# A gated delta rule prepared two heads ahead, its rates beside the first projection, and a residual kept on chip

## The diff under test

- The residual h of the first block stays where it is in SBUF; the normed x goes to a new tile above it, and the store and the load go. The context is loaded at the start. Squares of h and of the context are taken in one pass with one Ln and one Exp. The delta output is cleared by GpSimd instead of VectorE.
- The gate rows of the modulation (`gated`) are made after the rates projection instead of before the norms.
- Rates: both directions at once on 40 rows instead of 8 rows twice, in five steps that stand between the projections and convolutions of head 0.
- The preparation of a head is cut in two. The early part (`conv`, `square`, `unit`, `tokens`) of head h+2 stands beside the chunk steps of head h; the late part (`open`, `gram`, `eliminate`) of head h+1 and the projections of head h+2 stand beside the solving of head h. The early part waits for four marks of head h and not for its end.
- The tail keys (`k_tail`) are weighed by ScalarE instead of GpSimd.
- `INVERSE_BEFORE`, which places the inverse in the DMA queue, gets a second definition; the old one stands below it in the file and is the one in force.

```diff
+INVERSE_BEFORE = {(("head", h + 3), 0): h for h in range(DN - 3)}
+INVERSE_BEFORE.update({(("fourier_in",), n): DN - 3 + n for n in range(3)})
...
 INVERSE_BEFORE = {(("head", h + 2), 0): h for h in range(DN - 2)}
 INVERSE_BEFORE.update({(("fourier_in",), 0): DN - 2, (("fourier_in",), 1): DN - 1})
...
-    store_residual(k, "mid", DEPTH - 1)
-    ac.wait_ge(*k.at("h_stored", "mid"))
...
+def inputs_scalar(k, s):
+    ac, t = k.ac, k.t
+    for mark in k.ends(("ffn", DEPTH - 1)):
+        ac.wait_ge(*mark)
+    for i in range(NC_CTX):
+        ac.dma_start(s["ctx"][:, i, :], t["ctx"][i * P:(i + 1) * P, :]).then_inc(*k.up(f"ctx_in_{i}", i, step=16))
+    ac.dma_start(s["gain_final"][:, :], t["k_final"].to_broadcast([P, D])).then_inc(*k.up("gain_final_in", 0, step=16))
+    squares, junk, count = s["final"]["squares"], s["final"]["junk"], NC_X + NC_CTX
+    for i in range(count):
+        if i >= NC_X:
+            ac.wait_ge(*k.at(f"ctx_in_{i - NC_X}", i - NC_X))
+        ac.wait_ge(*k.now("squared"))
+        source = k.h[:, 1 + i, :] if i < NC_X else s["ctx"][:, i - NC_X, :]
+        ac.activation(junk[:, :], source, ACT.Square, accum_out=squares[:, i:i + 1]).then_inc(*k.up("squared"))
+    ac.wait_ge(*k.now("squared"))
+    ac.activation(squares[:, 0:count], squares[:, 0:count], ACT.Ln, scale=1.0 / D, bias=k.eps).then_inc(*k.up("squared"))
+    ac.wait_ge(*k.now("squared"))
+    ac.activation(squares[:, 0:count], squares[:, 0:count], ACT.Exp, scale=-0.5).then_inc(*k.up("rms_rate", "final"))
+    k.up_key("rms_rate", "ctx")
+    norm_scalar(k, s["norm_ctx"])
+    norm_scalar(k, s["norm_mix"])
+    for i in range(NC_X):
+        ac.dma_start(t["scratch_h"][META + i * P:META + (i + 1) * P, :], s["x"][:, i, :]).then_inc(*k.up("h_stored", step=16))
+    k.up_key("h_stored", "x")
+    k.leave("inputs", "scalar")
+
+
...
+    columns_vector(k)
...
-        ve.scalar_tensor_tensor(out=x[:, i, :], in0=x[:, i, :], scalar=s["final"]["squares"][:, i:i + 1],
+        ve.scalar_tensor_tensor(out=x[:, i, :], in0=k.h[:, 1 + i, :], scalar=s["final"]["squares"][:, i:i + 1],
                                 in1=s["gain_final"][:, :], op0=ALU.mult, op1=ALU.mult).then_inc(*k.up("x_normed", i))
...
+def inputs_pool(k, s):
+    for mark in k.ends(("ffn", DEPTH - 1)):
+        k.po.wait_ge(*mark)
+    k.po.memset(s["o"][:, :, :], 0.0).then_inc(*k.up("o_cleared", 0))
...
+def rate_scalar(k, s, h, step):
+
+    ac, c = k.ac, k.c
+    g, w, tail, cum, beta = (s[x][BOTH, :] for x in ("log_decay", "softplus", "tails", "cum", "beta"))
+    if step == 0:
+        ac.wait_ge(*k.full(("piece", k.index[("ab",), 0])))
+        ac.activation(beta, rates_source(k, 0), ACT.Sigmoid).then_inc(*k.up("rates_act", "beta"))
+    if step == 1:
+        ac.wait_ge(*k.at("rates", "least"))
+        ac.activation(w, w, ACT.Exp).then_inc(*k.up("rates_act"))
+        ac.wait_ge(*k.now("rates_act"))
+        ac.activation(w, w, ACT.Ln, bias=c["one"][BOTH, :]).then_inc(*k.up("rates_act", "softplus"))
+    if step == 2:
+        ac.wait_ge(*k.at("rates", "tails"))
+        ac.activation(g, cum, ACT.Exp).then_inc(*k.up("rates_act", "grown"))
+        ac.activation(tail, tail, ACT.Exp).then_inc(*k.up("rates_act", "tails"))
+
+
...
+def rate_tensor(k, s, h, step):
+    if step != 4:
+        return
+    pe = k.pe
+    pe.wait_ge(*k.at("rates", "minus"))
+    pe.wait_ge(*k.at("rates_act", "tails"))
+    for x, kinds in enumerate(((s["beta"], s["tails"]), (s["log_decay"], s["cum"]))):
+        out = ("columns", x)
+        for mark in k.open(out, k.turn("main", range(8))):
+            pe.wait_ge(*mark)
+        for kind, rows in enumerate(kinds):
+            for n in range(NCH):
+                at = (kind * NCH + n) * (32 + DN)
+                ins = pe.transpose(k.view(out, P, at, at + 32 + DN), rows[BOTH, n * P:(n + 1) * P], k.c["ident"][BOTH, BOTH])
+        ins.then_inc(*k.filled(out))
+
+
+def first_units():
+
+    yield [("rate", 0, 0), ("rate", 0, 1)]
+    yield from ([("project", 0, x)] for x in range(3))
+    for x, step in enumerate((2, 3, 4)):
+        yield [("conv", 0, x)]
+        yield [("rate", 0, step)]
+    yield from list(early_units(0))[3:]
+
+
+def early_units(h):
 
     if h < DN:
-        yield [("clear", h, 0), ("clear", h, 1)]
         yield from ([("conv", h, x)] for x in range(3))
         for x in range(2):
             yield [("square", h, x)]
             yield [("unit", h, x)]
         yield from ([("tokens", h, x)] for x in (1, 2))
-        for d in range(2):
-            yield [("open", h, d)]
-            yield [("gram", h, d)]
+
+
+def late_units(h):
+
+    if h < DN:
+        yield [("clear", h, 0), ("clear", h, 1), ("open", h, 0)]
+        yield [("gram", h, 0)]
+        yield [("open", h, 1)]
+        yield [("gram", h, 1)]
         yield [("eliminate", h, 0)]
-    if h + 1 < DN:
-        for x in range(3):
-            yield [("project", h + 1, x)]
-            yield from ([] for _ in range(2))
+
+
+def projected_units(h):
+    if h < DN:
+        yield from ([("project", h, x)] for x in range(3))
+
+
+def prepare_units(h):
+
+
+    before = list(late_units(h + 1)) + list(projected_units(h + 2))
+    yield from before
+    yield from ([] for _ in range(SOLVED - len(before)))
+    yield from early_units(h + 2)
+
+
+SOLVED = 3 * (len(LEVELS) - FIRST_LEVEL) + 2
 
...
 def delta_turns():
-    for x in range(3):
-        yield ("project", 0, x)
-    yield from (x for unit in prepare_units(0) for x in unit)
+    yield from (x for unit in first_units() for x in unit)
+    second = list(projected_units(1)) + list(early_units(1))
+    yield from (x for unit in alternate(late_units(0), iter(second)) for x in unit)
     for h in range(DN):
-        streams = [direction_units(h, d) for d in range(2)] + [prepare_units(h + 1)]
+        streams = [direction_units(h, d) for d in range(2)] + [prepare_units(h)]
         yield from (x for unit in alternate(*streams) for x in unit)
+
+
+def head_left(k, h):
+
+    return [mark for d in range(2) for mark in (k.at("sides", h, d), k.at("tails", h, d), k.full((h, d, "qk")),
+                                                k.at("opened", h, d, "qh"))]
 
...
-        for d in range(2) if h >= 2 else ():
-            for mark in k.ends(("direction", h - 2, d)):
-                ve.wait_ge(*mark)
+        for mark in head_left(k, h - 2) if h >= 2 else ():
+            ve.wait_ge(*mark)
...
 def solve_scalar(k, s, h, d):
+    ac, b, head = k.ac, set_of(s, h, d), s["heads"][h % 2]
     key = (h, d, "w")
-    k.ac.wait_ge(*k.full(key))
-    k.ac.activation(set_of(s, h, d)["t"][:, :], k.view(key, P, 0, T2), ACT.Copy).then_inc(*k.read(key))
-
-
-def solve_pool(k, s, h, d):
-    po, b, head = k.po, set_of(s, h, d), s["heads"][h % 2]
-    po.wait_ge(*k.full((h, d, "w")))
+    ac.wait_ge(*k.full(key))
+    ac.activation(b["t"][:, :], k.view(key, P, 0, T2), ACT.Copy).then_inc(*k.read(key))
     for n in range(NCH):
         x = span_of(n)
-        ins = po.tensor_scalar(b["tail"][:, x], head["ktok"][:, x], s["column"][:, d, TAIL, n, h:h + 1], None, ALU.mult)
+        ins = ac.activation(b["tail"][:, x], head["ktok"][:, x], ACT.Copy, scale=s["column"][:, d, TAIL, n, h:h + 1])
     ins.then_inc(*k.up("tails", h, d))
...
     s = k.second
+    inputs_pool(k, s)
     delta_pool(k, s)
...
     s = k.second
-    modulations_tensor(k, s)
     inputs_tensor(k, s)
     rates_tensor(k, s)
+    modulations_tensor(k, s)
     delta_tensor(k, s)
```

More of the change, by code:

```diff
@@ L60, with first_token, tiles_of, halves_of_layer @@
 HALVES = [(0, HALF), (HALF, L)]
+def first_token(l):
+    return META if l == DEPTH - 1 else 0
+def tiles_of(l):
+    return TILES[1:] if first_token(l) else TILES
+def halves_of_layer(l):
+    a = first_token(l)
+    middle = (a + L) // 2
+    return [(a, middle), (middle, L)]
+TWO = [(0, 512), (512, T2)]
+BQ, BK, AV, BV, CV, TOKW = 0, 256, 384, 512, 640, 768
+DI, DG = 0, 256
+SHIFT1, SCALE1, GATE1, SHIFT2, SCALE2, GATE2 = range(6)
+ADAS, ADA_PARTS, UPS = 12, 4, D_FF // MIX
+BETA, TAIL, MINUS_BE, GC = range(4)
+INCLUSIVE = 2 * len(LEVELS) + 1
+GATES, GATES_EARLY = 4 * KD, 20
+FILL_BANKS = (6, 7)
+GATES_IN = 4
+BLOCK = 16
+BLOCKS = P // BLOCK
+FIRST_LEVEL = LEVELS.index(BLOCK)
+INVERSE_BEFORE = {(("head", h + 3), 0): h for h in range(DN - 3)}
+INVERSE_BEFORE.update({(("fourier_in",), n): DN - 3 + n for n in range(3)})
 def first_token(l):
@@ L2472, in delta_layout @@
     sp.top, sp.end = rest
+    top = sp.top
+    for name in ("log_decay", "softplus", "tails", "restart"):
+        s[name] = sp.take(f"rates_{name}", [32 + DN, T2])
+    s["rate"] = sp.take("rate", [32 + DN, 1])
+    sp.top = top
     for two in s["begun"]:
@@ L2519, in rates_tensor, with rates_source @@
     k.user_of[i] = key
-    out = ("columns",)
-    for mark in k.open(out, k.turn("main", range(8))):
-        pe.wait_ge(*mark)
-    for d in range(2):
[L2524 to L2539, removed]
+def rates_source(k, first):
```

(56 more changed lines are left out.)

117 lines of the change are left out of this document (40 added, 77 removed).

## The computation

```python
x = rms_norm(x, ln_final)                      # the first block's end
hc = modulate(rms_norm_2(ctx, norm_pre_mix), csh1, csc1)
hx = modulate(rms_norm_2(x, norm_pre_mix), sh1, sc1)
...
qkv = silu(dwconv1d(p[..., OFF_Q:OFF_Z], conv_qkv))
q = l2norm(q) * (DN_HEAD_DIM ** -0.5)
k = l2norm(k)
beta = sigmoid(p[..., OFF_B:OFF_A])
g = -exp(a_log) * softplus(a + dt_bias)
...
l_mat = where(lower_strict, bc[..., :, None] * kk * decay, 0.0)
sol = triangular_solve(l_mat, rhs, left_side=True, lower=True, unit_diagonal=True)
u, w = sol[..., :dv], sol[..., dv:]
k_tail = kc * exp(g_last[..., None] - gc)[..., None]
q_head = qc * exp(gc)[..., None]
def step(s, xs):
    q_h, qk_i, u_i, w_i, k_t, gl = xs
    v_new = u_i - w_i @ s
    o = q_h @ s + qk_i @ v_new
    s = s * exp(gl) + k_t.T @ v_new
    return s, o
```

## The kernel as it stood

| | |
|---|---|
| time, median of 3 runs | 4669.47 us (4664.44 to 4671.52) |
| profiled execution | 4670.68 us |
| span of its trace | 4669.2 us, granted TensorE clock 0.864 |
| TensorE matmul | 3883.7 us busy, 83% |
| VectorE | 1552.2 us, 33% |
| ScalarE | 1368.8 us, 29% |
| GpSimd | 1284.7 us, 28% |
| h stored to landed (`scratch_h<-h`) | x16, 5.7 us |
| h read back (`h<-scratch_h`) | x12, 4.9 us |

### One profiled run, no edit

How to read it: one execution, slowest core, us unless ns; L and a number is a source line. 1 busy time by engine, 2 the same in 40 slices (tenths; PEclk the granted TensorE clock), 3 DMA queues, 4 the chain that set the end, 5 groups by cost and what they waited for, 6 DMA issues and landing times. The chain is left out here.

```text
span 4669.2 us, 53085 instructions
## 1 busy us (share of the span) xinstructions
PE 3883.7 (83%) x21979; PEld 3246.5 (70%) x21979; DVE 1552.2 (33%) x2556; ACT 1368.8 (29%) x2298; POOL 1284.7 (28%) x1170
## 2 busy tenths in 40 slices
PE   5689878878999778987868997479999879796998
PEld 4467677767997657776858996257677764675776
DVE  1333324543420143324542321333334321214541
ACT  3222332233221322333243221333333320323222
POOL 3111112144543311112144542012232120433543
PEclk9777788888999878798978998668898879897999
DMA  5011111152432301111152433100001002231222
GB/s 178 19 39 35 35 55 44 45 164 78 135 127 77 97 21 41 41 60 43 52 155 99 136 127 104 42 23 19 21 20 32 10 17 66 81 99 46 94 90 77
DMA packets 142055, 320.35 MB, mean 69 GB/s; under 512 B 48118, under 2 KB 59766, under 8 KB 141558
## 3 DMA queue, kind: packets, MB, share of 16 engines
q1 hardware_dynamic: 122160, 278.72, 19.1%
q10 hardware_dynamic: 19654, 38.23, 2.4%
HBM read 287.68 MB, written 33.52 MB: 69 GB/s over the span
## 5 line engine op out<-in xcount | busy, mean ns | idle before, releaser
L228 POOL TENSOR_TENSOR weights_lo<-weights,weights_hi 128x1024 fp32r<-128x1024 f32 (+1 forms) x422 | 904.5, 2144 | 2317.0 <-ACT weights_hi L225 2317.0
L219 PE MATMUL psum<-uT_hi,weights_hi 128*128 128x264 f32 (+1 forms) x2816 | 871.4, 309 | 47.8 <-issue 20.4
L219 PE MATMUL psum<-uT_hi,weights_lo 128*128 128x264 f32 (+1 forms) x2816 | 852.0, 303 | 0.0
L219 PE MATMUL psum<-uT_lo,weights_hi 128*128 128x264 f32 (+1 forms) x2816 | 850.3, 302 | 0.0
L225 ACT ACTIVATE weights_hi<-weights 128x1024 fp32r<-128x1024 f32 (+1 forms) x422 | 404.5, 959 | 1106.3 <-PE psum L219 759.4
L219 PEld LDWEIGHTS psum<-uT_hi,weights_hi 128*128 128x128 f32 x2816 | 592.0, 210 | 84.4 <-issue 53.3
L219 PEld LDWEIGHTS psum<-uT_hi,weights_lo 128*128 128x128 f32 x2816 | 590.8, 210 | 0.0
L219 PEld LDWEIGHTS psum<-uT_lo,weights_hi 128*128 128x128 f32 x2816 | 589.2, 209 | 0.0
L219 PE MATMUL psum<-hT,weights 128*128 128x512 f32 (+1 forms) x736 | 267.3, 522 | 6.9 <-DVE hT L228 5.8
L219 PE MATMUL psum<-weights_hi,middle_hi 128*128 128x512 f32 (+1 forms) x572 | 225.6, 394 | 9.7 <-POOL middle_lo L228 9.7
L219 PEld LDWEIGHTS psum<-hT,weights 128*128 128x128 f32 x736 | 140.6, 194 | 124.5 <-issue 116.9
(11 more groups left out here) (422 smaller groups left out, 6859.2 us busy)
## 6 DMA issues: line engine op xcount, KB each, us to landing
weights<-in_stream SPq DMA_DIRECT2D x443, 512.0 KB, 3.6
scratch_gate<-yT SPq DMA_DIRECT2D x32, 264.0 KB, 2.2
gate<-scratch_gate SPq DMA_DIRECT2D x32, 264.0 KB, 3.5
scratch_h<-h ACTq DMA_DIRECT2D x16, 512.0 KB, 5.7
weights<-in_stream SPq DMA_DIRECT2D x64, 128.0 KB, 2.9
scratch_gate<-yT SPq DMA_DIRECT2D x32, 256.0 KB, 2.1
gate<-scratch_gate SPq DMA_DIRECT2D x32, 256.0 KB, 3.4
h<-scratch_h ACTq DMA_DIRECT2D x12, 512.0 KB, 4.9
```

Source lines behind the costliest of these rows:

```text
L219: return self.engine.matmul(*a, **k) if self.engine else SILENT
L228: return self.engine.tensor_tensor(*a, **k) if self.engine else SILENT
```

## A guess before measuring

The prediction took TensorE to bound the heads, and chains of other engines and DMAs the part ahead of them. Its terms, 30 + 15 + 18 = 63 us off, gave 4606 us, between 4570 and 4640.

## Timing with the edit

The kernel needs nearly the same time, 0.28% more.

The changed kernel took 4687.36 us (median of 13 runs, 4672.38 to 4699.12), the kernel before 4673.01 us in 13 runs of the same sessions (4654.4 to 4685.15). The ratio is 1.0028, with a 95% interval of 1.0015 to 1.0042: about 0.3% slower. The profiled execution took 4683.8 us.

The account below looks back on a forecast made before the run.

Parts of the forecast that it names:

- Step 1: Ahead of the first context transpose: squares begin when the last residual is added, so transposes start near 2902, 30 us less.
- Step 2: Rates and first heads: head 0's projection beside the rates, 30 us, against some 15 us before the first flip; net 15 off.
- Step 3: Heads: length chain beside the chunk steps, projections as filler for the solving; 2 to 3 us per head off, 18 in all.
- The way to the other side: Heads: chunk steps starve behind convolutions and squares, clock low, 9 us more per head, 63 over seven; 4687 us; slower 0.04.
- The rival: Heads: ScalarE's 12 tail-key weighings per head delay the first chunk steps; named with the experiments, no chance given.

## Afterwards

### Why the prediction was wrong

The forecast was 4606 us, 63 us below the 4669 of before, from three terms: 30 us off at the start, 15 off for the rates and the first heads, 18 off in the heads. The kernel came out 0.3% slower (4687.36 us against 4673.01, ratio 1.0028, 1.0015 to 1.0042). By the marks of the two traces the terms measured 32 us off, 4 us on and 43 us on. The step that failed most is that of the heads; in the second the cost was half of what it came to.

**The main cause.** The change puts the preparation of head h+2 up to the token transposes beside the chunk steps of head h. The unit lengths in it are a chain over ScalarE, TensorE, ScalarE twice and VectorE, and the chunk steps are a chain over TensorE, ScalarE and VectorE. Each engine works its list in order, so links of one chain wait for links of the other: a state update whose product was in PSUM by 3402.77 us started at 3406.35 behind the scaling of q, and the next chunk matmul at 3410.14 behind the second length's matmuls. The head period, from one flip of the inverse (the transposes that open a head's solving) to the next, went from 95.4 to 109.1 us. With the old order of the units and everything else changed, it was 96.7 us and the kernel took 4625.61 us, 0.9% faster than before: the order of the units makes the change slow. With the chain of the lengths left out, the two orders differed by 3.9 us per head instead of 12.4, and by 7.4 us in the whole time (4574.81 against 4567.43) instead of 61.8: two thirds of the loss per head are this chain. With the squares, lengths and token transposes back beside the solving, three turns behind the flip, and only the convolutions left beside the chunk steps, the period was 99.1 us and the kernel took 4665.21 us.

The Trainium skill, PSUM — Partial Sum Buffer, section "Engine vs sequencer instructions", states that the queues of ScalarE, VectorE and GpSimd are strictly first in, first out and that matmuls start in program order. The trace agrees: the update at 3406.35 waited for nothing of its own for about 3.6 us and started behind the scaling that its list has ahead of it.

**The clock.** Of 13.8 us per head, 5.4 are the same matmuls at a lower granted clock (0.84 over five heads for 0.89), 8.4 are idle TensorE. The clock was 0.94 in a stretch of 8 us in which TensorE was busy for 3.67, and 0.50, the lower of its two levels (1.2 GHz), in the next, busy for 3.24. Chunk matmuls then took 0.64 us a pair for 0.39. When the chain stood right behind the flip, the same fall hit the matmuls that grow the inverse, 5.22 us for 2.8, the clock over five heads was 0.78 and the period 119.5 us: the place of a stall decides which matmuls pay for it.

**Step 1, the start: right.** I had taken 30 us off for the residual kept in SBUF and the merged norm. From the end of the first block's last matmul to the first context transpose it was 46.2 us before and 13.7 after, 32.5 less. The squares began at 2888.58 us, 6.3 before the 2894.84 at which ScalarE had the stored residual in the kernel before; I had said some 6.

**Step 2, rates and first heads: the gain near, the cost too small by half.** I had taken 30 us off for rates beside the projection of head 0, less 15 for the projection and early part of head 1 ahead of the first flip, most of which was to lie hidden in the wait for the first inverse. With the old order of the units and the rest as changed, the stretch from the first transpose to the first flip was 162.5 us against 188.1 before, so the gain was 25.6 us. The cost was 29.3 us (191.8 against 162.5). The projections do not lie in the wait for the inverse; they delay the inverse itself, because two of head 1's three projections stand between the gram matrices of head 0's two directions, and GpSimd needs the blocks of both. In the trace of the changed kernel the blocks of the first direction go out at 3030.44 us, those of the second only at 3057.97, behind 22.8 us of projections (10.49 and 12.28); with the old order they go out at 3023.45 and 3030.09. The inverse comes at 3084.71 instead of 3054.62, 30.1 us later, which is the whole cost. The chain of head 1's lengths holds TensorE idle for 10.57 and 4.41 us there, but inside the wait for the inverse: with that chain left out the order cost 28.3 us ahead of the first flip, almost the same. The timeline of the changed kernel ahead of its first flip:

```profile
3030.44 3.62 SPq L287 DMA_DIRECT2D scratch_blocks<-delta_lt  x8
...
3043.34 12.28 PE L251 MATMUL psum<-hT,weights 128*128 128x512 f32 x32
...
3057.97 3.61 SPq L287 DMA_DIRECT2D scratch_blocks<-delta_lt  x8
...
3068.42 2.08 PE L251 MATMUL psum<-head_square,ones 128*128 128x512 f32 x2 [10.57 <-ACT head_square L257]
...
3084.71 0.30 SPq L287 DMA_DIRECT2D scratch_inverse<-delta_inverse  x1
```

The rates seem to have gained more by being done once than by their place, though no run separates the two: before, the second direction's pass began on VectorE 17.2 us behind the first's (2989.91 and 2972.73), and that pass is gone, while in the changed kernel the second part of the rates starts only at 2979.82 us, after all three projections, since it is listed behind them.

**Step 3, the heads: wrong in sign; this is the step that failed.** I took 2 to 3 us per head off, 18 in all, because TensorE's stall for the squares may shrink beside the chunk steps. The same passage said that the chunk steps lose their filler and wait behind convolutions and tail keys, but the sum gave this no price, and the crossing of the two chains none either. From the first flip to the Fourier part, which follows the heads, the kernel took 43.3 us longer. TensorE's waits in the kernel after, 3207 to 3753 us (total us, times, longest):

```profile
PE psum L251 <- ACT head_square L257: 31.8, 10, 4.2
PE psum L254 <- issue: 20.8, 5, 4.2
PE psum L251 <- ACT delta_new L257: 17.8, 10, 2.4
PE psum L251 <- ACT delta_t L257: 7.8, 5, 1.6
```

Two rows of the kernel before, in its own five heads:

```profile
PE psum L219 <- ACT head_square L225: 29.2, 10, 4.1
PE psum L219 <- ACT delta_new L225: 1.0, 6, 0.2
```

The stall for the squares did not shrink: 31.8 us in five heads for 29.2. Three waits came to it. The largest, 20.8 us under `issue`, is that of the token transposes, which need the scaled keys: the profile names no releaser, but in the timeline they start at 3417.89, right behind the scaling by the length that ends at 3417.79. The kernel before has no such wait; there the token transposes stand between growth products. The 17.8 us are for `delta_new`, ScalarE's copy in a chunk step. They are 17.8 with the lengths left out as well, so they are not the chain's: one such copy, whose product was done by 3391.61, starts at 3393.66 behind a SiLU that had waited for VectorE's convolution. The 7.8 are for a copy that stands with the tail keys. Beside the solving the chain cost 7.4 us per head (96.7 with it, 89.3 without), beside the chunk steps 15.9 (109.1 and 93.2).

**The way to the other side** was named with its size: the chunk steps starve behind convolutions and squares, 9 us more per head over seven heads, 4687 us. The direction and the place came true; that 4687 was met within 1 us is luck. The loss was 13.8 us per head in five heads and 13.0 in the first, but the last two heads, which have no early part beside them, were 29.3 and 9.2 us shorter than before (20.35 of the 29.3 are a wait for the eighth head's inverse that is gone), so that the heads together lost 43 us and not 63, and the start had gained 28 us by the first flip and not 45. A slower kernel had been given a chance of 0.04. The lost filler, the 28 us of projections per head, is not what made the chunk steps slow: with nothing beside them they took 17.9 us in the seventh head, TensorE idle for 3.0, and 42.7 us in the third with the early part beside them.

**The rival.** The move of the tail keys to ScalarE is not the cause. With them back on GpSimd the kernel took 4700.48 us (ratio to before 1.0062, 1.0036 to 1.0087), with 109.9 us per head: GpSimd needed 6.97 us for both directions, and the first chunk step and the first convolution waited for that.

**What stays open.** The remaining 3.9 us per head between the orders without the chain: in the trace of the new order without it VectorE is busy 7.68 of 8 us with convolutions in front of state updates, and with convolutions there and the chain elsewhere the period was 2.4 us above the old order. The chunk steps of one head, from the first matmul to the next flip, took 42.7 us in the new order with the whole early part, 25.2 us without the lengths, and 17.9 in the seventh head with nothing beside them. That points to the convolutions and away from the missing projections, but the convolutions were not moved alone. The 29.3 us ahead of the first flip are read from the timelines; no run moved the projections of head 1 behind the second gram matrix and left the rest.

### What to carry to other kernels

Two serial chains that cross the same in-order engines are a poor pair to alternate unit by unit: links of one wait for links of the other, which busy times don't show. Here the chain of the lengths cost 15.9 us per head beside the chunk steps and 7.4 beside the solving. Work that needs mainly one engine and whose result nobody waits for soon (the projections) is a better filler for a serial chain, and a second chain is better placed beside the stretch with the most independent matmuls per turn, though not behind a long list of other work on the engine of its first link: right behind the flip, with ScalarE's 24 weighings ahead of it, a head took 119.5 us. Work that looks hidden in a wait must also be checked for standing ahead of what the wait is for, as the projections did ahead of the first inverse. When several changes come together, a stage-by-stage subtraction at common marks shows which part gains; here the kernel was 28 us ahead at the first flip and lost 43 us behind it.

### What the runs showed of the hardware

The switch between Ln and Exp takes 1.30 us from the start of the table load to the start of the activation behind it (3403.78 to 3405.08). The Trainium skill, ScalarE: Activation LUTs, section "What ACT_TABLE_LOAD costs", gives about 1283 ns for the load, with which the trace agrees (1.28), and a drain of about 1380 ns more, 2.66 us in all, which this trace does not show: the load at 3403.78 starts right behind an activation that ends at 3403.77, and the next starts when it ends. The measured 1.30 us holds here.

How much the place of a stall matters was the surprise: with the length chain right behind the flip, where TensorE waited 6.79 us and the growth products behind it ran at half the clock, a head took 119.5 us; with it and all that follows three turns later, the same work took 99.1 us. Of the 20.4 us between them 11.5 are the same matmuls at a granted clock of 0.78 instead of 0.90, and 8.9 are idle TensorE.
